# The compression branch moved into the first projection, six modulation tiles summed there, their column sums in the output stage

### What is the reference?

```python
def _compress(kv, pos, w1, w2):
    n_cmp = (s - NSA_CMP_LEN) // NSA_CMP_STRIDE + 1              # 31 blocks of 32 rows, stride 16
    blocks = kv[:, :, idx] + pos
    flat = blocks.reshape(..., n_cmp, NSA_CMP_LEN * HEAD_DIM)
    return jax.nn.gelu(flat @ w1) @ w2

def hybrid_mixer(h, w_in, w_out, ...):
    z = h @ w_in                                                 # 512x1024 @ 1024x2840
    q_n, kc, vc, ks, vs, kw, vw, g_n, q_m, k_m, v_m = jnp.split(z, points, axis=-1)
    gates = jax.nn.sigmoid(g_n)
    # inside nsa_mixer: kc = rms_norm(_compress(kc, ...), k_gain); vc = _compress(vc, ...)
    return jnp.concatenate([o_nsa, o_moba], axis=-1) @ w_out

def first_block(x, c, ada_w, ada_b, ...):
    mod = silu(c) @ ada_w + ada_b                                # 1024 @ 1024x6144
    sh1, sc1, g1, sh2, sc2, g2 = jnp.split(mod, 6, axis=-1)
    h = rms_norm(x, ln1_g) * (1.0 + sc1) + sh1
    x = x + g1 * hybrid_mixer(h, ...)
    h = rms_norm(x, ln2_g) * (1.0 + sc2) + sh2
    return x + g2 * sparse_moe(h, ...)                           # 32 experts, top 4
# a second block (convolution, attention, product-key experts) and a final norm follow
```

### Which lines change?

Compression and the sigmoid of the gates lose their stages. The new stage projects the tiles in the order 1, 0, 2, 3, 4, 5, since tile 1 holds the compression's inputs. TensorE puts the compression's transposes and products between the parts of tiles 2 to 5, four products at a time after each of the four row tiles. VectorE sums six modulation tiles in this stage, from half tiles loaded into unused columns of z in two buffers. The eight sums over partitions all stand in the output stage, where six stood.

```diff
-    def half(self, pe, ht, half, freed=None, n_freed=0):
+    def half(self, pe, ht, half, freed=None, n_freed=0, after=None):
...
+            if after is not None:
+                after(t)
...
+EARLY_TILES = 6
...
+ORDER = (1, 0, 2, 3, 4, 5)
...
+def project_and_compress(env, mod, c_act, ht, z, kct, vc, gs, pieces):
...
+        w1 = [a.rearrange("p (a m) -> p a m", a=PAIRS) for a in (env.spare[:, 0:2 * D], mod[:, 0:2 * D])]
+        twice = mod[:, 0:2 * D].rearrange("p (n t r e) -> p n t r e", n=2 * GROUPS, t=NT, r=2)
+        half_tile = [z[:, :, 3 * W:4 * W], z[:, :, 4 * W:5 * W]]
+        kvt = env.spare[:, 2 * D:4 * D].rearrange("p (c g s) -> p c g s", c=2, g=GROUPS)
...
+        acc = ps("acc", [P, NT, W]); turned = ps("turned", [P, 2, S]); hps = ps("hps", [P, 2, W])
+        pps = turned[:, 0, 0:2]
+        ops = turned[:, 1, 0:2 * GROUPS * HD].rearrange("p (c g e) -> p c g e", c=2, g=GROUPS)
+        kps = turned[:, 0, 0:GROUPS * N_CMP].rearrange("p (g n) -> p g n", g=GROUPS)
...
+        parts = ((C_KS, 2, 1), (C_QN, 8, 0), (C_KW, 2, 1), (C_QM, 8, 2), (C_KM, 8, 3))
+        of_tile = lambda j: [i for i, (c0, heads, _) in enumerate(parts) if (c0 + heads * HD - 1) // W == j]
+        first_ms = lambda i: sum(heads for _, heads, _ in parts[:i])
...
+            def half_load(i):
+                n, half = i // 2, i % 2
+                if i >= 2:
+                    sp.wait_ge(a_summed, i - 1)
+                sp.dma_start(half_tile[half], d["ada_w"][half * W:(half + 1) * W, LATER[n] * W:(LATER[n] + 1) * W].rearrange("(k p) n -> p k n", p=P)
+                             ).then_inc(a_landed[half], 16)
...
+            for i in range(5):
+                half_load(i)
+            pieces.load_tile(sp, d["w_in"], ORDER[2] * W, cols[ORDER[2]])
+            sp.dma_start(w1[0], d["cmp_w1"][0].rearrange("(a r) m -> r a m", r=P)).then_inc(w1_landed, 16)
+            for i in range(5, 7):
+                half_load(i)
+            pieces.load_tile(sp, d["w_in"], ORDER[3] * W, cols[ORDER[3]])
+            for i in range(7, 9):
+                half_load(i)
+            sp.wait_ge(turn, 2 * GROUPS)
+            sp.dma_start(w1[1], d["cmp_w1"][1].rearrange("(a r) m -> r a m", r=P)).then_inc(w1_landed, 16)
+            pieces.load_tile(sp, d["w_in"], ORDER[4] * W, cols[ORDER[4]])
+            for i in range(9, 12):
+                half_load(i)
+            pieces.load_tile(sp, d["w_in"], ORDER[5] * W, cols[ORDER[5]])
...
+            def turn_rows(n):
+                pe.wait_ge(doubled, n + 1)
+                if n >= 2:
+                    pe.wait_ge(low_moved, n - 1)
+                    pe.wait_ge(high_moved, n - 1)
+                for t in range(NT):
+                    last = nc.tensor.transpose(turned[:, n % 2, t * P:(t + 1) * P], twice[:, n, t].rearrange("p r e -> p (r e)"), env.const("ident"))
+                last.then_inc(turn, 1)
+            def position(c, t):
+                if t == 0:
+                    pe.wait_ge(w1_landed, 16 * (c + 1))
+                    pe.wait_ge(paired, 1)
+                    pe.wait_ge(low_moved, 2 * GROUPS)
+                    pe.wait_ge(high_moved, 2 * GROUPS)
+                for a in range(t * PAIRS // NT, (t + 1) * PAIRS // NT):
+                    last = nc.tensor.matmul(pps[:, c:c + 1], w1[c][:, a, :], pos2[:, c, a:a + 1], start=(a == 0), stop=(a == PAIRS - 1))
+                if t == NT - 1:
+                    last.then_inc(poss, 1)
+            def hide(c, t):
+                for a in range(t * PAIRS // NT, (t + 1) * PAIRS // NT):
+                    last = nc.tensor.matmul(hps[:, c, 0:GROUPS * N_CMP].rearrange("p (g n) -> p g n", g=GROUPS), w1[c][:, a, :],
+                                            kvt[:, c, :, 2 * a:2 * a + CMP_STRIDE * (N_CMP - 1) + 1:CMP_STRIDE],
+                                            start=(a == 0), stop=(a == PAIRS - 1))
+                if t == NT - 1:
+                    last.then_inc(hidden, 1)
+            def widen():
+                pe.wait_ge(small_landed, 48)
+                for c in range(2):
+                    pe.wait_ge(gelu, c + 1)
+                    for g in range(GROUPS):
+                        last = nc.tensor.matmul(ops[0:N_CMP, c, g, :], hid[:, c, g * N_CMP:(g + 1) * N_CMP], w2[:, c, :], start=True, stop=True)
+                last.then_inc(out, 1)
+            def turn_keys():
+                pe.wait_ge(normed, 1)
+                for g in range(GROUPS):
+                    last = nc.tensor.transpose(kps[0:AUG, g, :], kc[0:N_CMP, g, :], env.const("ident")[0:N_CMP, 0:N_CMP])
+                last.then_inc(kturn, 1)
+            tiles.multiply(pe, ht)
+            tiles.multiply(pe, ht, freed, 0)
+            turn_rows(0)
+            turn_rows(1)
+            tiles.half(pe, ht, 0, freed, NT)
+            turn_rows(2)
+            turn_rows(3)
+            tiles.half(pe, ht, 1, after=lambda t: position(0, t))
+            tiles.half(pe, ht, 0, freed, 2 * NT, after=lambda t: position(1, t))
+            tiles.half(pe, ht, 1, after=lambda t: hide(0, t))
+            tiles.half(pe, ht, 0, freed, 3 * NT, after=lambda t: hide(1, t))
+            tiles.half(pe, ht, 1)
+            widen()
+            tiles.half(pe, ht, 0, freed, 4 * NT)
+            turn_keys()
+            tiles.half(pe, ht, 1)
...
+            for q, j in enumerate(ORDER):
+                if q == 3:
+                    act.wait_ge(a_summed, 12)
+                if q == 4:
+                    gelu_of(1)
                 for t in range(NT):
-                    tiles.ready(act, j, t)
-                    nc.scalar.copy(z[:, t, j * W:j * W + n], acc[:, t, 0:n]).then_inc(freed, 1)
-                for m in range(2 * j + 4, min(2 * j + 6, 2 * len(cols))):
-                    pieces.round(act)
-                at = 0
-                for i, (c0, heads, g) in enumerate(parts):
-                    if last_tile(i) == j:
-                        act.wait_ge(summed, i + 1)
-                        cut = ms[:, :, at:at + heads]
-                        nc.scalar.activation(cut, cut, ACT.Sqrt, bias=eps[:], scale=1.0 / HD).then_inc(root, 1)
-                    at += heads
+                    tiles.ready(act, q, t)
+                    nc.scalar.copy(z[:, t, j * W:j * W + cols[j]], acc[:, t, 0:cols[j]]).then_inc(freed, 1)
+                if q == 4:
+                    act.wait_ge(k_sums, 1)
+                    nc.scalar.activation(kms[0:N_CMP], kms[0:N_CMP], ACT.Sqrt, bias=eps[0:N_CMP], scale=1.0 / HD).then_inc(k_root, 1)
+                if q == 1:
+                    keep_low(0)
+                    keep_low(1)
+                if q + 2 < len(cols):
+                    for m in range(2):
+                        pieces.round(act)
+                for i in of_tile(j):
+                    act.wait_ge(summed, i + 1)
+                    cut = ms[:, :, first_ms(i):first_ms(i) + parts[i][1]]
+                    nc.scalar.activation(cut, cut, ACT.Sqrt, bias=eps[:], scale=1.0 / HD).then_inc(root, 1)
+                if q == 1:
+                    keep_low(2)
+                    keep_low(3)
+                if q == 3:
+                    gelu_of(0)
+            act.wait_ge(freed, NT * len(cols))
+            nc.scalar.activation(gs[:], z[:, :, C_G:C_G + 24], ACT.Sigmoid)
...
+            def sum_half(i):
+                n, half = i // 2, i % 2
+                own = mod[:, ada_tile(LATER[n])]
+                dve.wait_ge(a_landed[half], 16 * (n + 1))
+                for k in range(4):
+                    ins = nc.vector.scalar_tensor_tensor(own, half_tile[half][:, k, :], c_act[:, 4 * half + k:4 * half + k + 1], own, ALU.mult, ALU.add)
+                    if k < 3:
+                        chain(ins)
+                ins.then_inc(a_summed, 1)
+                dve.wait_ge(a_summed, i + 1)
+            def keep_high(n):
+                dve.wait_ge(turn, n + 1)
+                nc.vector.tensor_copy(kvt[high, n // GROUPS, n % GROUPS, 0:S - 1], turned[high, n % 2, 1:S]).then_inc(high_moved, 1)
...
+            for i in range(5):
+                sum_half(i)
+            for q, j in enumerate(ORDER):
+                if q == 4:
+                    keys()
+                    scale_keys()
+                if of_tile(j):
+                    dve.wait_ge(freed, NT * (q + 1))
+                    square_sums(j)
+                if q == 0:
+                    for n in range(2 * GROUPS):
+                        c0 = (C_KC, C_VC)[n // GROUPS] + n % GROUPS * HD
+                        nc.vector.tensor_copy(twice[:, n], z[:, :, c0:c0 + HD].unsqueeze(2).to_broadcast([P, NT, 2, HD])).then_inc(doubled, 1)
+                if q == 1:
+                    keep_high(0)
+                    keep_high(1)
+                if q + 2 < len(cols):
+                    for m in range(2):
+                        pieces.split(dve)
+                scale_heads(j)
+                if q == 0:
+                    sum_half(5)
+                    sum_half(6)
```

(168 more changed lines are left out.)

98 lines of the change are left out of this document (1 added, 97 removed).

### What does the profiler show before the change?

The page is one execution under the profiler, slowest core; times in us unless marked ns, Lnnn a source line. Parts: engine busy times, 40 slices in busy tenths (PEclk is TensorE's granted clock), DMA queues, the critical chain, the costliest instruction groups (busy, mean ns, idle before and its releaser), DMA issues. The chain is left out here.

```text
span 3812.3 us, 39707 instructions
## 1 busy us (share of the span) xinstructions
PE 3361.5 (88%) x13912; PEld 2319.9 (61%) x13912; DVE 2906.1 (76%) x4728; ACT 1391.8 (37%) x1697; POOL 711.0 (19%) x720
## 2 busy tenths in 40 slices
PE   7969969999999999993889999878888888888876
PEld 4857757777777777772768687644444443443432
DVE  4566668999999999994788264288888878888885
ACT  2223536777777777773213353111111111111110
POOL 0000001000000000001000010034444444444442
PEclk9968979999999999996899999889999999999999
DMA  5243039999999999995223303299999999999997
GB/s 200 90 167 127 21 122 343 374 373 366 379 368 373 374 365 379 368 370 186 69 78 111 100 1 111 103 380 416 421 410 421 416 409 413 415 419 410 419 421 322
DMA packets 253621, 1106.23 MB, mean 290 GB/s; under 512 B 21233, under 2 KB 30577, under 8 KB 187601
## 3 DMA queue, kind: packets, MB, share of 16 engines
q1 hardware_dynamic: 166130, 521.50, 37.8%
q0 software_dynamic: 80640, 562.07, 35.9%
q10 hardware_dynamic: 6720, 20.97, 1.4%
HBM read 1071.44 MB, written 33.03 MB: 290 GB/s over the span
## 5 line engine op out<-in xcount | busy, mean ns | idle before, releaser
L2349 PE MATMUL peer_acc<-peer_rows,peer_diag 128*128 128x512 f32 x2048 | 983.7, 629 | 216.8 <-DVE peer_diag L2501 216.3
L1665 DVE TENSOR_TENSOR moe_w_lo<-ring,moe_w_hi 128x2048 fp32r<-128x2048 f32 x384 | 861.7, 2286 | 51.5 <-ACT moe_w_hi L1581 51.4
L2349 PEld LDWEIGHTS peer_acc<-peer_rows,peer_diag 128*128 128x128 f32 x2048 | 391.8, 200 | 745.6 <-issue 417.1
L1581 ACT ACTIVATE moe_w_hi<-ring 128x2048 fp32r<-128x2048 f32 x384 | 713.6, 1913 | 110.3 <-DMA ring<-in_exp_w 68.1
L2284 POOL DMA_INDIRECT peer_rows<-in_peer_uv,peer_ids x512 | 567.8, 1109 | 942.4 <-PE peer_acc L2349 693.7
L2496 DVE CUSTOM_DVE_ANT_0 peer_rows<-peer_rows,peer_h 128x1024 f32<-128x1024 f32 x512 | 618.8, 1223 | 156.8 <-DMA peer_rows<-in_peer_uv,peer_ids 147.9
L2408 ACT ACTIVATE peer_gelu<-peer_dot 128x2 f32<-128x2 f32 x256 | 52.0, 203 | 1129.3 <-DVE peer_dot L2496 1129.2
L1444 POOL COPY moe_col<-slots 128x1 uint32 (+1 forms) x32 | 54.7, 1708 | 1067.9 <-PE moe_tp L1473 972.2
L2501 DVE TENSOR_SCALAR peer_diag<-consts_sb,peer_gelu,peer_gates 128x128 f32<-128x128 f32 x512 | 162.3, 386 | 68.1 <-ACT peer_gelu L2408 67.1
L241 DVE TENSOR_TENSOR mix_lo<-ring,mix_hi 128x2048 fp32r<-128x2048 f32 (+1 forms) x52 | 116.7, 2255 | 75.6 <-ACT mix_hi L232 75.0
L1490 PE MATMUL moe_yp<-moe_w_hi,moe_hidt_hi 128*128 128x512 f32 x512 | 168.5, 410 | 3.6 <-DVE moe_hidt_lo L1660 3.6
(11 more groups left out here) (449 smaller groups left out, 5812.9 us busy)
## 6 DMA issues: line engine op xcount, KB each, us to landing
ring<-in_exp_w SPq DMA_DIRECT2D x384, 1024.0 KB, 7.2
ring<-in_w_in SPq DMA_DIRECT2D x38, 1024.0 KB, 5.2
ring<-in_ada_w SPq DMA_DIRECT2D x16, 1024.0 KB, 7.7
y_rows<-moe_y ACTq DMA_DIRECT2D x32, 512.0 KB, 6.9
ring<-in_ada_w SPq DMA_DIRECT2D x4, 2048.0 KB, 18.2
ring<-in_w_out SPq DMA_DIRECT2D x8, 1024.0 KB, 5.0
ring<-in_peer_wq SPq DMA_DIRECT2D x4, 2048.0 KB, 18.5
peer_rows<-in_peer_uv,peer_ids POOLq DMA_INDIRECT x512, 12.5
```

The costliest lines, as they stand in the source:

```text
L1581: nc.scalar.activation(w_hi[:, slot, :], env.ring[:, slot, :], ACT.Copy).then_inc(hi_done, 1)
L1665: nc.vector.tensor_tensor(w_lo[:, slot, :], env.ring[:, slot, :], w_hi[:, slot, :].bitcast(F32), ALU.subtract).then_inc(lo_done, 1)
L2349: last = nc.tensor.matmul(acc[:, t % 2, q, :], diag[:, n % SL], rows[:, n % SL, D + q * W:D + (q + 1) * W], start=first, stop=final)
```

### How long did it take before?

| What | Value |
|---|---|
| Time, median of 3 runs | 3819.66 us (3812.83 to 3824.1) |
| Profiled execution: time, span | 3814.12 us, 3812.3 us |
| Busy of the span: TensorE, VectorE, ScalarE | 3361.5, 2906.1, 1391.8 us |
| Stretch 84 to 132 us: TensorE busy, VectorE busy, granted clock | 48.00 of 48.00 us, 25.16 us, 1.00 |
| Stretch 195 to 222 us: the same | 15.02 of 27.00 us, 17.30 us, 0.56 |

### Did it help?

Change in run time: -0.55%.

The changed kernel took 3800.93 us (median of 6 executions, 3784.08 to 3805.35) where the kernel before took 3821.88 us in the same call (6 executions, 3812.83 to 3841.2): ratio 0.9945, interval 0.9927 to 0.9964. It is 21 us faster, 0.55%, and not the 32 to 35 us of the sum; the time lies 2 us above the range. In two later calls the same changed kernel had medians of 3793.94 and 3792.26 us beside 3821.95 and 3823.94 us of before: ratios 0.9921 (0.9899 to 0.9944) and 0.9924 (0.9897 to 0.9951), or 28.0 and 31.7 us. The profiled execution took 3805.35 us with a span of 3803.3 us, the slowest of its six. The one of before (3814.12 us) was among the fastest of its kernel. So the spans of these two traces, 3812.3 and 3803.3 us, differ by 9.0 us only.

What follows compares the result with a forecast made beforehand. It took TensorE to bound the first projection, then idle 65 us; 189 plus 16, 5, 7 and some 2 us replaced 254.00, gaining 35 us, less about 3 for sums. Predicted 3785 us, range 3768 to 3799.

Steps and rivals of the forecast that it cites:

- the sum: Up to attention's start: 189 plus 16, 5 and 7 gives 217 us, some 2 us of stage change; finally 32 to 35 us gained.
- the range: Forecast range of the kernel's time, 3768 to 3799 us around 3785 us.
- 16 us of compression work at the full clock: In the projection: compression products at full clock, 13.5 us, with sixteen transposes add about 16 us to TensorE.
- one stall of 5 us: In the projection: TensorE's position products wait about 5 us for copies behind VectorE's sixteen head-scaling operations and weight splits.
- a tail of 7 us: At the projection's end: compressed keys and last norm follow the fifth tile, covered only by the 12 us narrow tile.
- 2 us of stage change: Between projection and attention: some 2 us added to the 217 us, where attention began at 254.00 us before.
- a plain halving: Compression products of 12.94 and 13.89 us at half clock would take half at the full clock, 13.5 us.
- the twelve half tiles: Modulation on VectorE in the projection: 48 operations of about 0.75 us, 38 us with gaps, fit its idle time.
- The rival, a projection starved to half clock: In-order sums waiting for two-buffered loads starve TensorE; the projection's 128 us double, about 3905 us; chance of slower 0.02.
- two more column sums: In the output stage: each two records of 0.6 to 1.06 us, taking back about 3 us.
- the rest moves up whole: Behind the change: nothing later overlaps it, so the remainder starts earlier by the full gain, 32 to 35 us, 0.9%.
- The 35 us: Gain at attention's start: 217 us and some 2 us of stage change, where 254.00 was.

### Why was the prediction right in direction and wrong in size?

**The main cause.** Moving the compression branch into the projection took 31 to 36 us out of the path (attention's first product came at 250.0 to 254.0 us before and at 218.2 to 219.3 us after, three traces each), and 2.3 to 4.3 us of it went back behind attention. The gain came out below the forecast since two attention stages behind the change, the first and the second mixer's, have no fixed length. TensorE's granted clock toggles in them, and the same products take longer in executions with more of the half clock. The first attention took 206.2, 214.6 and 214.5 us in three traces of the kernel before, and 219.7, 214.5 and 206.1 us in three of the changed kernel. Two pairs of executions with nearly equal lengths of both stages put the worth of the change at 29 to 31 us:

| Kernel | First attention | Second attention | Span |
|---|---|---|---|
| before, first trace | 206.16 us | 101.10 us | 3812.3 us |
| changed, third trace | 206.05 us | 100.80 us | 3781.7 us: 30.6 less |
| before, second trace | 214.63 us | 101.10 us | 3817.3 us |
| changed, second trace | 214.46 us | 100.80 us | 3788.5 us: 28.8 less |

The executions of a pair come from different calls; the kernel before had medians of 3821.88, 3821.95 and 3823.94 us in the three calls.

The first trace of the changed kernel took 219.71 and 114.10 us, 26.6 us more than the first trace of before in these two stages. The whole account of that pair is 35.8 us gained up to attention, 26.6 us lost in the two attention stages, 3.1 us lost between them, and 2.9 us gained behind the second: 9.0 us. For the median gain of 21 us the same cause is inferred, as only the slowest of those six executions was traced. Five of the six took 3800.79 to 3805.35 us at a mean clock of 0.941 to 0.944 over the span, and the sixth 3784.08 us at 0.949.

**Right in its end, with two terms off in opposite ways: the projection stage.** The prediction put attention's start at 219 us: the old end of the projection at 189 us, 16 us of compression work at the full clock, one stall of 5 us, a tail of 7 us and 2 us of stage change. It was 218.24 us, where 254.00 was, and that nearness is in part luck. The stall came as foreseen, 5.31 us at the position products, behind VectorE's copies. The full clock came too: 27 us of products at half clock became 16.7 us (4.7, 3.8, 4.1 and 4.1 us of the four groups), though that is more than the 13.5 us of a plain halving. But from its first product to the end of its last the projection grew from 127.9 to 152.3 us: by the stall and 19.1 us more, where 16 were predicted. Some 2.3 us of that is half clock behind the stall, which the sum left out (a stretch of 6.02 us where the next one with the same work took 3.69). The tail was 3.0 us and not 7: VectorE ended at 215.6 us, TensorE at 212.7. The stage change took 2.6 us, and the first product came 1.0 us earlier than before. VectorE had room for the twelve half tiles: 48 operations of 752 ns, 36.1 us. The rival, a projection starved to half clock at about 3905 us in all, did not come: the stretch ran at a mean granted clock of 0.96. (By its own terms that price is 3785 + 128 = 3913 us.)

**Nearly right: the output stage.** About 3 us were foreseen for two more column sums in the stage behind attention. The stage lost 4.2 us up to the first transpose of h (37.8 instead of 33.6 us): 1.88 us of products and 2.36 us of a new wait. The root of the second norm stands behind the copies of the last sums in ScalarE's list. Up to the last w_in product of the second mixer, the stages from the output stage on took 2.3 to 4.3 us longer in three traces of the changed kernel than in three of before (1719.4 to 1721.2 us for 1716.9 to 1717.1 us).

**Wrong: that the rest moves up whole.** This is the step that failed. "Nothing after this overlaps it, so the rest moves up whole" treated what follows as a block of fixed length and gave 32 to 35 us, where 21 us were measured. The work is fixed: the same 1280 TensorE records, VectorE busy for 142 us, ScalarE for 88 us. The time isn't. At a mean granted clock of 0.90, 0.86, 0.85 or 0.83 the same attention takes 206, 214.6, 214.5 or 219.7 us. The second mixer's attention, which the change does not touch, took 100.8 us at 0.93 and 114.1 us at 0.82. One attention stage alone thus moves the time by up to 13.5 us, over a third of the forecast gain. The trace of before had the warning in it: from 254 to 334 us the clock is a mean of 0.71 to 0.93 in stretches of 20 us, while TensorE is busy for 17 to 19 of each 20 us. The 35 us also rested on that one trace. Its compression was the slowest of three (position products of 12.94 us, 10.67 and 10.82 in the others, attention's start at 254.00 us for 250.41 and 250.04), and its first attention was the shortest. And the sum's own net, 35 less 3, is 32 us or 3788 us; the forecast of 3785 us took the upper end.

The Trainium skill says of this clock, in "TensorE: Matmul & The Clock Gate", Part 1: The HAM clock gate, that the watch on the engine's activity is free-running and "doesn't reset when your kernel starts", so that the number of its first products that run at the slow clock differs from run to run. These traces show run-to-run differences far behind a kernel's start as well, 206 to 220 us for one attention stage. Whether the phase of that watch makes them no run here shows.

**What stays open.** Why the clock toggles as it does, and whether the changed kernel meets long attention stages more often than the kernel before. Its way into attention is not shown to be worse: TensorE idles for 5.6 us there (8.9 us in the kernel before), and the first 20 us of attention ran at a mean clock of 0.50, 0.71 and 0.71 in three traces of it and of 0.71, 0.50 and 0.50 in three of before. Nor does the entry alone set the length, as an entry at 0.71 went with 206.2, 214.5 and 206.1 us. With seven unused products in that gap the first 20 us ran at 1.00 in both traces taken. The median was 10.5 us lower than the unaltered kernel's in one call and 4.2 us in another, with overlapping intervals both times.

### What carries over to other kernels?

Where a stage that binds TensorE leaves VectorE idle, a small chain that stood alone at half clock can be spread through it, and its cost can be summed from the rows: durations at half clock times about 0.6 (27 us became 16.7 us here), plus the stalls that in-order lists make, plus some half clock behind each stall (2.3 us here). A forecast below 1% needs more than one trace of before: first look where the granted clock of the stages behind the change toggles, take their lengths from several executions, and make the range at least that wide. To tell what a change is worth, compare executions whose untouched stages took the same time, and look out for small copies that nobody waits for yet in front of an operation that somebody does (2.36 us here; another order was not tried).

### What did the runs show of the hardware that was not expected?

The lengths of a stage with a toggling clock came in a few values in these traces: 206.1, 206.2; 214.4, 214.5, 214.5, 214.6; 219.7 us for the first attention without added products, over both kernels and one with a pause ahead of it. The second attention took 100.8 or 101.1 us in four traces and 114.0 or 114.1 us in five. Once, in a trace of the kernel before, it stayed near half clock to its end: 180.2 us at a granted clock of 0.51, with 174.43 us of it busy, and that execution took 3910.92 us. Half clock did not lift there though the engine was busy for 97% of the stage.
